# Casting the weights through buffers in SBUF, and both layers' adaLN set-up at the start, in a two-layer decoder trunk

## What was changed

The casts are collected in a list while the program is built and are issued together by `flush_casts`: chunks of 128 rows by at most 1024 columns are loaded with the cast from HBM into one of three 256 KB buffers in SBUF and stored from there to HBM, both on GpSimd's queue. That makes 196 chunks, of which the first 24 are w_in and the first 174 are all but down1. Both layers' adaLN slabs come ahead of all casts, and the code in the first tile's FFN that loaded layer 1's is gone. The buffer `rd` of the attention becomes another name of `ln_mu` of the layer-1 mixer.

```diff
-    rd = kb.sb("rd", [128, T], F32)
-    b_rd = Buf("rd")
...
+    rd, b_rd = ln_mu, b_ln_mu
...
+    NSTG = 3
+    stg = [kb.sb(f"stg{i}", [128, 1024], BF16) for i in range(NSTG)]
+    b_stg = [Buf(f"stg{i}") for i in range(NSTG)]
+    cast_jobs = []
+
     def cast_rows(name, dst, src, nrows):
         bl = []
+        ncols = src.shape[1]
         for r0 in range(0, nrows, 128):
-            b = Buf(f"{name}{r0}")
-            kb.dma(dst[r0:r0 + 128, :], src[r0:r0 + 128, :], [], [b], eng="pool")
-            bl.append(b)
+            for c0 in range(0, ncols, 1024):
+                cw = min(1024, ncols - c0)
+                b = Buf(f"{name}_{r0}_{c0}")
+                cast_jobs.append((src[r0:r0 + 128, c0:c0 + cw], dst[r0:r0 + 128, c0:c0 + cw], cw, b))
+                bl.append(b)
         b_w[name] = bl
+
+    def flush_casts():
+        n = len(cast_jobs)
+        slot = {}
+
+        def ld(i):
+            si = kb.rr("stg", NSTG)
+            slot[i] = si
+            kb.dma(stg[si][:, 0:cast_jobs[i][2]], cast_jobs[i][0], [], [b_stg[si]], eng="pool")
+
+        def st_(i):
+            si = slot[i]
+            kb.dma(cast_jobs[i][1], stg[si][:, 0:cast_jobs[i][2]], [b_stg[si]], [cast_jobs[i][3]], eng="pool")
+
+        for i in range(min(NSTG - 1, n)):
+            ld(i)
+        for i in range(n):
+            if i + NSTG - 1 < n:
+                ld(i + NSTG - 1)
+            st_(i)
+        cast_jobs.clear()
...
-    for n in range(12):
-        ada_slab(0, n)
-    ada_finish(0)
+    for l_ in range(2):
+        for n in range(12):
+            ada_slab(l_, n)
+        ada_finish(l_)
...
     cast_rows("down1", down_b[1], down_w[1], FF)
+    flush_casts()
...
-            if l == 0 and t == 0:
-                ada_slab(1, pr)
-                if pr == 10:
-                    ada_slab(1, 11)
-                    ada_finish(1)
```

## What the kernel has to compute

```python
def reference(x, c, positions, ada_w, ...):          # x: (8, 4096, 1024) f32, 2 layers
    c_act = jax.nn.silu(c)
    for layer in range(2):
        mod = c_act @ ada_w[layer] + ada_b[layer]     # ada_w: (2, 1024, 6144) f32
        sh_m, sc_m, g_m, sh_f, sc_f, g_f = jnp.split(mod, 6, axis=-1)
        h = modulate(x, norm_mix_g[layer], sh_m, sc_m)
        if layer % 2 == 0:                            # w_in (1024, 2560), w_out (1024, 1024)
            y = mixer_ab(h, positions, ab_w_in, ..., ab_w_out)
        else:                                         # pw1 (1024, 2048), pw2 (1024, 1024)
            y = conformer_conv(h, conv_pw1_w, ..., conv_pw2_w, conv_pw2_b)
        x = x + g_m[:, None, :] * y
        h = modulate(x, norm_ffn_g[layer], sh_f, sc_f)
        # up_w (2, 1024, 5632), down_w (2, 2816, 1024)
        x = x + g_f[:, None, :] * conv_ffn(h, ffn_up_w[layer], ..., ffn_down_w[layer])
    return x
```

## The kernel as it stood

| | |
|---|---|
| time, median of 2 runs | 6209.55 us (6185.07 and 6234.02) |
| profiled execution, own time | 6189.07 us |
| its span on the slowest core | 6187.5 us (cores: 6161.9 to 6187.5) |
| busy: TensorE matmul, weight load | 4314.8 us (70%), 1894.1 us (31%) |
| busy: VectorE, ScalarE | 2938.8 us (47%), 2373.7 us (38%) |
| GpSimd's DMA queue, q0 | 28800 packets, 73.41 MB, 10.1% of 16 engines' span |
| the other DMA queue, q1 | 782400 packets, 530.74 MB, 29.7% |
| HBM read, written | 648.32 MB, 77.40 MB |
| TensorE busy, 40 slices, in tenths | 0001678767878589766878589767878579767888 |
| DMA busy, 40 slices, in tenths | 9998165331424124332434124332434124332334 |

### One profiled run, no edit

One profiled execution on the slowest core, in us unless ns is written; L12 is line 12 of the kernel. 1 busy time (PEld: TensorE's weight loads), 2 busy tenths in 40 slices (PEclk: granted clock), 3 DMA queues, 4 the chain that ended last, 5 costly groups with the idle time before them and its releaser, 6 DMA issues.

```text
span 6187.5 us, 64784 instructions; the slowest of 8 cores (6161.9 to 6187.5 us)
## 1 busy us (share of the span) xinstructions
PE 4314.8 (70%) x20112; PEld 1894.1 (31%) x20112; DVE 2938.8 (47%) x4078; ACT 2373.7 (38%) x4978; POOL 66.6 (1%) x120
## 2 busy tenths in 40 slices
PE   0001678767878589766878589767878579767888
PEld 0000233323333233323333233324333243324333
DVE  0110652654626563654626563654626554545626
ACT  0001252532625343532625343532625343542525
POOL 1010000000000000000000000000000000000000
PEclk9998589975999679975989679875989669875899
DMA  9998165331424124332434124332424134332334
GB/s 153 129 122 109 35 129 133 100 96 49 120 94 141 40 81 124 94 96 62 114 97 145 43 79 124 94 96 53 126 94 141 33 82 125 98 105 53 101 105 119
DMA packets 811533, 608.28 MB, mean 98 GB/s; under 512 B 16896, under 2 KB 781696, under 8 KB 808704
## 3 DMA queue, kind: packets, MB, share of 16 engines
q1 hardware_dynamic: 782400, 530.74, 29.7%
q0 software_dynamic: 28800, 73.41, 10.1%
HBM read 648.32 MB, written 77.40 MB: 117 GB/s over the span
## 4 chain that ended last, share of the span: by engine, by line
PE 38%; DVE 28%; issue 11%; ACT 10%; another core or an unknown queue 8%; DMA 5%; DVEq 1%; SPq 0%; ACTq 0%; POOL 0%; POOLq 0%
PE p_pb L230 35%; DVE s_acc L246 9%; DVE s_arena L238 3%; DVE s_rd L252 3%; DVE s_tf L252 3%; DVE s_tf L238 3%; PE p_pb L228 3%; DMA s_slab<-ada_w 3%; ACT s_zs L234 2%; DVE s_rstd_t L252 2%; ACT s_tf L235 1%; ACT L235 1%; ACT s_tb L234 1%; DVE s_tb L238 1%
## 5 line engine op out<-in xcount | busy, mean ns | idle before, releaser
L230 PE MATMUL p_pb<-s_hT,s_slab 128*128 128x512 bf16 x7936 | 2033.4, 409 | 985.6 <-DMA s_slab<-w_in_b 430.2
L230 PEld LDWEIGHTS p_pb<-s_hT,s_slab 128*128 128x128 bf16 x7936 | 789.0, 102 | 2198.4 <-issue 1467.8
L246 DVE SCALAR_TENSOR_TENSOR s_acc<-s_zs,s_cols,s_acc 128x512 f32<-128x512 f32 x1408 | 1048.9, 750 | 301.7 <-ACT s_halo L234 224.4
L230 PE MATMUL p_pb<-s_arena,s_slab 128*128 128x512 bf16 x4800 | 1054.8, 379 | 6.4 <-DMA s_slab<-down_b 3.2
L230 PEld LDWEIGHTS p_pb<-s_arena,s_slab 128*128 128x128 bf16 x4800 | 466.9, 98 | 599.6 <-issue 54.1
L235 ACT ACTIVATE s_acc<-p_pb,s_cols 128x512 f32<-128x512 f32 x704 | 549.5, 780 | 70.1 <-DVE s_arena L238 70.1
L234 ACT ACTIVATE s_tb<-p_pb 128x512 bf16<-128x512 f32 (+4 forms) x408 | 238.1, 594 | 753.1 <-PE p_pb L230 692.9
L234 ACT ACTIVATE s_tb<-s_xt 128x512 bf16<-128x512 f32 x256 | 160.1, 630 | 939.3 <-DVE s_xt L246 395.5
L246 DVE SCALAR_TENSOR_TENSOR s_xt<-p_pb,s_modc,s_xt 128x512 f32<-128x512 f32 x256 | 192.3, 751 | 560.2 <-PE p_pb L230 560.2
L234 ACT ACTIVATE s_zs<-p_pb 128x512 f32<-128x512 f32 x704 | 423.0, 601 | 89.9 <-PE p_pb L230 89.9
L230 PE MATMUL p_pb<-s_tb,s_cbf 128*128 128x512 bf16 (+1 forms) x416 | 168.6, 468 | 405.8 <-DVE s_tf L238 182.1
(11 more groups left out here) (87 smaller groups left out, 2942.5 us busy)
## 6 DMA issues: line engine op xcount, KB each, us to landing
s_slab<-up_b SPq DMA_DIRECT2D x352, 512.0 KB, 4.2
s_slab<-down_b SPq DMA_DIRECT2D x128, 704.0 KB, 5.0
s_slab<-dg_b SPq DMA_DIRECT2D x64, 992.0 KB, 4.9
s_slab<-w_in_b SPq DMA_DIRECT2D x40, 1024.0 KB, 9.9
s_slab<-pw_b SPq DMA_DIRECT2D x64, 512.0 KB, 5.4
s_slab<-ada_w POOLq DMA_DIRECT2D x24, 1024.0 KB, 15.7
up_b<-up_w POOLq DMA_DIRECT2D x16, 1408.0 KB, 66.4
s_xt<-xT SPq DMA_DIRECT2D x64, 256.0 KB, 6.2
```

Of the source, the lines that this page charges most:

```text
L230: return self.add("pe", lambda e: e.matmul(out, lhsT=lhsT, rhs=rhs, start=start, stop=stop), r, w)
L246: return self.add(eng, lambda e: e.scalar_tensor_tensor(out=out, in0=in0, scalar=scalar, in1=in1, op0=op0, op1=op1), r, w)
```

## A guess before measuring

Weight preparation was taken as the bound, with w_in loads stuck behind a flood of casts. At 5.1 us a chunk the first tile ends about 50 us earlier, the other seven unchanged: 6160 us, range 5960 to 6370.

## On the chip

The edit cost 1.9% of the run time.

The kernel with the change took 6350.07 us, the median of 11 executions, beside 6213.29 us for the kernel before, the median of 10. Executions in which one die ran at a lower clock are longer by some per cent with either kernel; without them, as in all times further down, the kernel took 6306 to 6311 us (once 6350) with the change and 6185 to 6193 us (once 6234) before it, and the ratio is 1.0194 (95% interval 1.0156 to 1.0233). The change made the kernel about 2% slower. The profiled execution took 6310.44 us.

A forecast was written before the change was run, and what follows sets the result against it.

The forecast's parts named there:

- The crowd of casts: Before the first projection: 92 large casts hold the five w_in loads 248.60 us; without them the first mixer starts some 240 us earlier.
- The casts would begin near 190 us: At the start: twelve more adaLN slabs, 19.13 us for three, come first; five or six 13.86 us waits leave the first FFN.
- The end of the first tile: Last FFN of first tile: up weights complete at 1077 us, down at 1190 us; the tile ends about 50 us earlier.
- About one store's full latency is paid per chunk: Cast loop on one queue: load waits for store, next store stands behind that load; estimated 5.1 us for each of 196 chunks.
- At 4 us a chunk: Faster case for the cast chunks: the early start of the first mixer binds, worth up to 240 us.
- The slow side: Beside the first tile's traffic a chunk takes 6.5 us, up weights complete only at 1321 us, kernel about 6405 us.

## Looking back

### Why the prediction was wrong

The forecast was 6160 us, 50 us faster than before, with a range of 5960 to 6370 us; the kernel took 6306 to 6311 us where the one before took 6185 to 6193 us, 2% slower. The range held that time, the direction was wrong. The path was right and one term too small.

The main cause of the slowdown is that the casts now pass one chunk (128 rows by at most 1024 columns) at a time at the pace of a store's completion. In the program's order each load that refills a buffer waits for the store issued just before it, so no two stores are ever in flight, and 174 chunks have to pass before layer 1's up weights are complete. With that order a chunk took 6.04 us and the first tile's last FFN could load those weights at 1241 us, where the kernel before did at 1109 us. With the store issued before the load, and nothing else altered, a chunk took 3.98 us, the load came at 883 us and the kernel took 5949 us: 4% under the kernel before, where the change had been 2% over.

Point by point:

- The crowd of casts that kept the DMA engines full at the start would go, and the first mixer would gain 240 us: right. Its output weights were loaded at 486 us instead of 726 us. (The forecast spoke of 92 casts at once; the program never had more than six in flight.)
- The casts would begin near 190 us because of the 12 more adaLN slabs: right, the first store went out at 189.88 us. With these slabs moved to the start and the casts left as before, the kernel took 33 us more: the casts began 80 us later, and the first FFN, free of the slabs, gave 50 us back. In the change that FFN waits for its casts, so up to the whole 80 us may stand in the time of the change (an estimate; no run shows it). The forecast had counted this later start, so it is not what failed.
- The end of the first tile would be set by its last FFN's up and down weights, ready after 174 and 196 chunks: right. TensorE worked 36 of the 240 us before the up weights were there.
- "About one store's full latency is paid per chunk", priced at 5.1 us from two stores on SyncE's queue in the kernel before, which landed in 2.51 and 5.5 us: the mechanism right, the size too small. This is the step that failed. In quiet a store landed about 4.5 us after its issue began, even less than 5.1 us; but the sum left out what else stands in a turn, the issue of the load (0.53 us) and some 0.5 us between a store's landing and the next issue. That makes 5.5 us. The rest came beside the tile's own weight loads, where GpSimd waited 6 to 9 us for a store and not 4.4. At 6.04 instead of 5.1 us, 174 chunks are 164 us more: 50 us faster becomes 114 us slower, against the 121 us that the span grew.
- At 4 us a chunk the start of the first mixer was to bind, worth up to 240 us: the worth came out, by luck. At 3.98 us the kernel gained 238 us, and layer 1's up loads still waited for their casts; TensorE worked 49 of the 122 us before them.
- The slow side was put at 6.5 us a chunk beside the first tile's traffic and 6405 us: this is what came about, at 6.04 us and about 6309 us.

What a store would cost behind a cast load could not be read before: no store from SBUF stood on GpSimd's queue in that kernel. When the loads were cut to 8 columns a store landed in 2.3 us, with the loads whole in 4.4 us, so about half of a store's time in quiet goes with the load's bytes; by which way is open. The Trainium skill, "DMA: Bandwidth & Descriptors", section "Anatomy of one DMA — SWDGE (gpsimd) path", gives 2.0 us and the bytes at 436 GB/s for a transfer from this queue, an estimate of 2.6 us for 256 KB. The 2.3 us agree with that estimate roughly, the 4.4 us do not.

Two rivals fell. With four buffers instead of three the kernel took 6303 to 6318 us, since the load still refilled the buffer just stored. Bandwidth was not the limit, as the DMA engines were 0.52 busy in the 240 us before layer 1's up weights were complete, and 0.80 busy in the same stretch once the order was changed.

### What to carry to other kernels

In a load and store loop on one in-order queue, ask which transfer each issue waits for, not how many buffers there are: if a refill waits for the store issued just before it, the loop runs at one completion a turn, and more buffers do not help while the prefetch distance grows with them. Price a turn as the issues and the wait together, with the store behind the load that goes ahead of it and beside the traffic of the stage that runs then, and multiply by the number of turns before the first use that waits. When a throttle at the start goes, follow every later consumer of the same stream: the 240 us won at the first projection were taken back by the seventh and eighth weight, layer 1's up and down.

### What the runs showed of the hardware

The time in which a 256 KB store from SBUF landed was halved, 4.4 to 2.3 us, by cutting the cast load issued 0.5 us ahead of it on the same queue from 1024 columns to 8. In the stretch of waiting, TensorE's granted clock was 0.58, close to the lower of its two levels (1.2 of 2.4 GHz), and TensorE worked 36 of those 240 us; it was 0.92 in the stretch where the first FFN's up weights were loaded and TensorE worked 60 of 70 us.

The casts from HBM to HBM held other queues back far more than the same casts through SBUF: the 992 KB stores of the diagonal matrices landed in 30.9 us in the kernel before and in 5.5 us after, and the 1 MB loads of w_in for the first tile in 194.8 us before and 6.7 us after (medians of the first 1000 us).
